# From the output projection to the first expert: slots, norm, router, top four, and the count of expert tasks

## The edit

- A raw slot of the projections is loaded again once its unit is split (`w_lo_ready`) instead of once it has been multiplied (`main_used`).
- `h2` holds only the normalised rows. The gain `ln1_g * (1 + sc2)` and the shift `ln1_b * (1 + sc2) + sh2` are held per channel on partitions, multiplied into the router's weights and applied on ScalarE when gathered tokens are copied out of PSUM, one ACTIVATE per 128 channels instead of two copies per 512.
- The first norm's own gain and shift of `x` (for the residual of the second norm) are done later on VectorE, in two operations a block instead of two operations after the normalising one.
- VectorE's order at the `w_o` columns is changed; three row broadcasts of 1 MB become small column loads.
- The router has its weights stationary (32 columns), sums in four groups of 32 partitions, and a second small product adds the groups up and turns them.
- The top four of both blocks are made together, and the one-hot masks in one operation over [2, 4, 32].
- Gate and up products of task 0 stand between the pieces of its gather; the side tables come behind them; the `b_down` products move from task 0 into task 1.
- Tasks 31 and on run singly, so that the number of tasks is 32 plus the further ones, not rounded up to an even number.

```diff
                 for u in range(4):
-                    sp.wait_ge(main_used, 4 * (GM + n) + u - 3)
+                    if n == 0:
+                        sp.wait_ge(main_used, 4 * GM + u - 3)
+                    else:
+                        sp.wait_ge(w_lo_ready, 4 * n + u - 3)
                     w = A["w_proj_a"] if u < 2 else A["w_proj_b"]
...
-                    sp.wait_ge(main_used, 4 * (GM + NPROJ + n) + u - 3)
+                    sp.wait_ge(w_lo_ready, 4 * (NPROJ + n) + u - 3)
...
             sp.wait_ge(res_done, 2 * NPROJ)
             ring_load(GU + 2, down_unit(0, 2))
-            sp.wait_ge(h2_done, 1)
             ring_load(GU + 3, down_unit(0, 3))
...
-            turns = sp.value_load(turns_i[0:1, 0:1], min_val=PAIRS - 1, max_val=PAIRS - 1 + EXTRA // 2)
-            with sp.Fori(0, turns) as q:
-                for m in range(2):
-                    turn_loads(q * 2 + (m + 1))
-            last = turns * 2 + 1
+            last = sp.value_load(turns_i[0:1, 0:1], min_val=1, max_val=EXTRA + 1) + (E - 2)
+            with sp.Fori(1, last) as X:
+                turn_loads(X)
...
-            pool.dma_start(bdown[:, :], A["b_down"][0]).then_inc(row_in["bdown"], 16)
-            pool.wait_ge(main_used, 4 * (GM + NPROJ))
-            pool.dma_start(g2_rows[:, :].rearrange("p (n f) -> p n f", n=4), mod_vector(3).partition_broadcast(E)
-                           ).then_inc(row_in["g2"], 16)
...
+            for col, src in ((sc2_col, mod_vector(2)), (sh2_col, mod_vector(1)), (ln1g_col, columns(A["ln1_g"][0, :])),
+                             (ln1b_col, columns(A["ln1_b"][0, :]))):
+                pool.dma_start(col[:, :].rearrange("p (n k) -> p n k", n=4), src.rearrange("n (p k) -> p n k", k=KPU)).then_inc(cols_in, 16)
             pool.dma_start(rw[:, :, :].rearrange("p (u k) e -> p u (k e)", k=KPU),
                            A["router_w"][0].rearrange("(u p k) e -> p u (k e)", k=KPU, p=P)).then_inc(row_in["rw"], 16)
             pool.dma_start(rb_row[:, :], A["router_b"][0:1, :]).then_inc(row_in["rb"], 16)
+            pool.dma_start(bdown[:, :], A["b_down"][0]).then_inc(row_in["bdown"], 16)
+            pool.wait_ge(main_used, 4 * (GM + NPROJ))
+            pool.dma_start(wide(g1_row, mod_vector(0)), mod_vector(0).partition_broadcast(P)).then_inc(row_in["g1"], 16)
+            pool.dma_start(g2_rows[:, :].rearrange("p (n f) -> p n f", n=4), mod_vector(3).partition_broadcast(E)
+                           ).then_inc(row_in["g2"], 16)
+            pool.wait_ge(mT_done, 2 * NPROJ)
+            for name, dst in (("ln1g", ln1g), ("ln1b", ln1b)):
+                pool.dma_start(dst[:, :], A[name.replace("ln1", "ln1_")][0, :].partition_broadcast(P)).then_inc(row_in[name], 16)
...
+            pe.wait_ge(cols_made, 1)
+            pe.wait_ge(row_in["rw"], 16)
+            pe.wait_ge(row_in["rb"], 16)
+            for k in range(KD):
+                pe.matmul(bank[0:1, 7, 0:E], shift_col[:, k:k + 1], rw[:, k, :], start=(k == 0), stop=False)
+            pe.matmul(bank[0:1, 7, 0:E], ones[0:1, 0:1], rb_row[:, :], start=False, stop=True).then_inc(shift_done, 1)
+
             pe.wait_ge(res_done, 2 * NPROJ)
-            for tb in range(TB):
-                pe.wait_ge(h2_done, tb + 1)
+            pe.wait_ge(shift_copied, 1)
+            for tb in range(TB):
                 for b in range(4):
+                    if b % 2 == 0:
+                        pe.wait_ge(h2_done, 2 * tb + b // 2 + 1)
                     for i in range(4):
                         k = 4 * b + i
                         last = T(bank[:, 4 * tb + b, i * P:(i + 1) * P], h2[:, tb, k * P:(k + 1) * P])
                     last.then_inc(h2T_done, 1)
+            pe.wait_ge(rw_scaled, 1)
+            pe.wait_ge(fold_made, 1)
             for tb in range(TB):
                 pe.wait_ge(h2T_copied, 4 * (tb + 1))
...
                 for k in range(KD):
...
+                    q = k % 4
+                    last = pe.matmul(bank[q * E:(q + 1) * E, 4 * tb, 0:P], rw[:, k, :], h2T[:, k, tb * P:(tb + 1) * P],
+                                     start=(k < 4), stop=(k >= KD - 4))
+                last.then_inc(logitT_done, 1)
+            for tb in range(TB):
+                pe.wait_ge(logitT_copied, tb + 1)
+                pe.matmul(bank[:, 1, tb * E:(tb + 1) * E], logitT[:, tb, :], fold[:, :], start=True, stop=False)
+                pe.matmul(bank[:, 1, tb * E:(tb + 1) * E], ones[0:1, :], shift_row[:, :], start=False, stop=True).then_inc(logit_done, 1)
+
+            pe.wait_ge(mask_done, 1)
+            pe.matmul(bank[:, 1, 2 * E:3 * E], tri_excl[:, :], mask[:, 0, :], start=True, stop=True)
+            pe.matmul(bank[:, 1, 3 * E:4 * E], ones[:, :], mask[:, 0, :], start=True, stop=False)
+            pe.matmul(bank[:, 1, 3 * E:4 * E], tri_excl[:, :], mask[:, 1, :], start=False, stop=True).then_inc(pos_done, 1)
+
...
+            def gather_one(g, pieces):
+
+                for b in pieces:
+                    if b == 0:
+                        pe.wait_ge(sel_ready, g + 1)
+                    pe.wait_ge(tok_copied, g * 4 + b)
+                    for c in range(4 * b, 4 * b + 4):
+                        for tb in range(TB):
+                            last = pe.matmul(bank[:, 7, (c % 4) * SLOTS:(c % 4 + 1) * SLOTS], h2[:, tb, c * P:(c + 1) * P],
+                                             sel[:, tb, 0:SLOTS], start=(tb == 0), stop=(tb == TB - 1))
+                    last.then_inc(gathered, 1)
...
                 if odd:
                     pe.wait_ge(tok_b_ready, g)
+                    if gather is gather_one:
+                        pe.wait_ge(gu_copied, X)
                 else:
-                    pe.wait_ge(tok_a_copied, g * 4)
+                    pe.wait_ge(tok_copied, g * 4)
                 for u in range(GUP):
                     gate_and_up(X, odd, u)
                     if u == 0:
                         turn_gate_up(X - 1)
+                    if biases:
+                        bias(2 * u)
+                        bias(2 * u + 1)
                     if scatters:
                         scatter(X - 2, u)
                     if odd and u >= 2:
...
+            gather(0, [0, 1], (6, 7))
+            pe.wait_ge(tok_copied, 1)
+            gate_and_up(0, 0, 0)
+            gather(0, [2], (6, 7))
+            pe.wait_ge(tok_copied, 2)
+            gate_and_up(0, 0, 1)
+            gather(0, [3], (6, 7))
+            over_count()
+            pe.wait_ge(tok_copied, 3)
+            gate_and_up(0, 0, 2)
+            over_rank()
+            pe.wait_ge(tok_copied, 4)
+            gate_and_up(0, 0, 3)
+            over_spreads()
             pe.wait_ge(combT_copied, 1)
             pe.wait_ge(bdown_scaled, 1)
-            pe.wait_ge(tok_a_copied, 4)
-            for u in range(GUP):
-                gate_and_up(0, 0, u)
-                for i in (2 * u, 2 * u + 1):
-                    tb, n = i // 4, i % 4
-                    if i == 0:
-                        pe.wait_ge(tables_done, 1)
-                    if i >= 2:
-                        pe.wait_ge(bias_copied, i - 1)
-                    pe.matmul(bank[:, 5 + i % 2, :], combT[:, tb * P:(tb + 1) * P],
-                              bdown[:, n * COLS:(n + 1) * COLS], start=True, stop=True).then_inc(bias_done, 1)
+            pe.wait_ge(tables_done, 1)
+            turn(1, 1, False, 1, biases=True)
             pe.wait_ge(bias_copied, GU)
-            turn(1, 1, False, 1)
-            turns = pe.value_load(turns_i[0:1, 0:1], min_val=PAIRS - 1, max_val=PAIRS - 1 + EXTRA // 2)
-            with pe.Fori(0, turns) as q:
+            singles = pe.value_load(turns_i[0:1, 0:1], min_val=1, max_val=EXTRA + 1)
+            with pe.Fori(0, FULL) as q:
                 turn(q * 2 + 2, 0, True, q + 2)
                 turn(q * 2 + 3, 1, True, q + 2)
-            last = turns * 2 + 1
+            turn(E - 2, 0, True, PAIRS)
+            with pe.Fori(0, singles) as i:
+                turn(i + (E - 1), 1, True, i + PAIRS, gather_one)
+            last = singles + (E - 2)
...
+            def token_piece(dst, src, b):
+
+                for c in range(4):
+                    k = 4 * b + c
+                    last = act_.activation(dst(k), src[:, :, c, :], ACT.Identity, scale=gain_col[:, k:k + 1], bias=shift_col[:, k:k + 1])
+                last.then_inc(tok_copied, 1)
...
+            def w_lo_of(n, u):
+                if n < NPROJ:
+                    w_lo_part(4 * (NPROJ + n) + u)
+
+            def residual(n, tb):
+
+                t = zG[:, tb, D + n * COLS:D + (n + 1) * COLS]
+                cols = slice(n * COLS, (n + 1) * COLS)
+                chain(dve.scalar_tensor_tensor(out=t, in0=g1_row[:, cols], scalar=1.0, in1=bank[:, 2 * (n % 2) + tb, :],
+                                               op0=ALU.add, op1=ALU.mult))
+                dve.scalar_tensor_tensor(out=x[:, tb, cols], in0=x[:, tb, cols], scalar=ALPHA, in1=t,
```

(146 more changed lines are left out.)

165 lines of the change are left out of this document (50 added, 115 removed).

## What the kernel has to compute

```python
h = x * (1.0 + sc1) + sh1
mix = hybrid_mixer(h, ...)            # ends with merged = sig(g_a)*(y_a @ w_proj_a) + sig(g_b)*(y_b @ w_proj_b); merged @ w_o
x = layer_norm(ALPHA * x + (1.0 + g1) * mix, ln1_g, ln1_b)
h = x * (1.0 + sc2) + sh2
logits = h @ router_w + router_b
top_v, top_i = lax.top_k(logits, 4)
top_w = softmax(top_v)
combine = sum(one_hot(top_i, 32) * top_w[..., None], axis=-2)
for e in range(32):
    g = minimum(h @ w_gate[e] + b_gate[e], 7.0)
    u = clip(h @ w_up[e] + b_up[e], -7.0, 7.0)
    act = g * sigmoid(1.702 * g) * (u + 1.0)
    out = out + combine[..., e:e + 1] * (act @ w_down[e] + b_down[e])
x = layer_norm(ALPHA * x + (1.0 + g2) * out, ln2_g, ln2_b)
```

## Baseline

| | before |
|---|---|
| median of 3 runs | 1970.68 us (1968.21 to 1972.89) |
| profiled execution, its own time | 1967.64 us |
| its span in the trace | 1965.9 us |
| TensorE (PE) busy | 1797.8 us, 91% of the span |
| VectorE (DVE) busy | 811.6 us, 41% |
| ScalarE (ACT) busy | 289.6 us, 15% |
| loads of `w_down` units (4 a task) | 136, of 1024 KB |

### Profiler output for the unedited kernel

How to read it: one execution, slowest core, us unless ns; L and a number is a source line. 1 busy time by engine, 2 the same in 40 slices (tenths; PEclk the granted TensorE clock), 3 DMA queues, 4 the chain that set the end, 5 groups by cost and what they waited for, 6 DMA issues and landing times.

```text
span 1965.9 us, 21447 instructions
## 1 busy us (share of the span) xinstructions
PE 1797.8 (91%) x7667; PEld 882.2 (45%) x7667; DVE 811.6 (41%) x1156; ACT 289.6 (15%) x535; POOL 41.3 (2%) x58
## 2 busy tenths in 40 slices
PE   1199999999999999878999999999999999999994
PEld 1144444544444687666443344443344443334441
DVE  6843434143231355655234433433433324433337
ACT  1000000010021333222111111110111111111111
POOL 4000000000000003000000000000000000000000
PEclk7589999999998999887999999999999999999997
DMA  9988888676843457661999999999999999999993
GB/s 381 416 320 308 309 299 301 232 292 233 329 150 104 138 175 256 220 251 62 383 420 421 422 421 422 422 422 421 422 421 422 422 422 421 422 421 422 422 396 128
DMA packets 133955, 652.21 MB, mean 332 GB/s; under 512 B 12338, under 2 KB 13674, under 8 KB 68610
## 3 DMA queue, kind: packets, MB, share of 16 engines
q1 hardware_dynamic: 128352, 641.77, 82.0%
q0 software_dynamic: 1664, 6.62, 1.1%
q10 hardware_dynamic: 3906, 3.37, 0.5%
HBM read 649.59 MB, written 2.13 MB: 332 GB/s over the span
## 4 chain that ended last, share of the span: by engine, by line
PE 77%; DMA 14%; DVE 6%; issue 1%; ACTq 1%; ACT 0%; SPq 0%; DVEq 0%
PE bank L626 26%; PE bank L890 19%; DMA late<-in_w_up 11%; PE bank L937 9%; PE bank L869 7%; PE bank L924 3%; PE bank L755 3%; PE bank L757 3%; PE bank L756 2%; DVE acc L1237 2%; PE bank L579 2%; DMA raw<-in_w_ada 2%; DMA raw<-in_w_o 1%; PE bank L700 1%; PE bank L698 1%
## 5 line engine op out<-in xcount | busy, mean ns | idle before, releaser
L626 PE MATMUL bank<-raw,hT 128*128 128x512 f32 x1152 | 504.3, 600 | 1.9 <-DVE hT L1261 1.9
L1566 DVE SCALAR_TENSOR_TENSOR out_acc<-bank,comb,out_acc 128x512 f32<-128x512 f32 x272 | 191.4, 745 | 438.2 <-PE bank L924 438.2
L626 PEld LDWEIGHTS bank<-raw,hT 128*128 128x128 f32 x1152 | 221.7, 193 | 279.2 <-issue 278.9
L1237 DVE SCALAR_TENSOR_TENSOR acc<-raw,condT,acc 128x2048 f32<-128x2048 f32 x96 | 225.4, 2351 | 219.8 <-DMA raw<-in_w_ada 217.1
L937 PE MATMUL bank<-late,act 128*64 128x512 f32 x1088 | 257.9, 605 | 2.0 <-DVE act L1584 2.0
L890 PE MATMUL bank<-raw,tok_b 128*64 128x512 f32 x816 | 186.4, 598 | 0.7
L890 PE MATMUL bank<-raw,tok_a 128*64 128x512 f32 x816 | 184.7, 595 | 0.0
L869 PEld LDWEIGHTS bank<-sel,h 128*128 128x128 f32 x1152 | 135.3, 194 | 40.9 <-issue 40.9
L869 PE MATMUL bank<-sel,h 128*128 128x128 f32 x1152 | 148.2, 283 | 0.0
L937 PEld LDWEIGHTS bank<-late,act 128*64 128x64 f32 x1088 | 69.4, 137 | 126.5 <-issue 124.4
L890 PEld LDWEIGHTS bank<-raw,tok_a 128*64 128x64 f32 x816 | 56.9, 137 | 113.7 <-issue 113.7
(11 more groups left out here) (266 smaller groups left out, 1343.0 us busy)
## 6 DMA issues: line engine op xcount, KB each, us to landing
late<-in_w_down SPq DMA_DIRECT2D x136, 1024.0 KB, 21.3
raw<-in_w_gate SPq DMA_DIRECT2D x102, 1024.0 KB, 20.3
raw<-in_w_up SPq DMA_DIRECT2D x102, 1024.0 KB, 22.4
raw<-in_w_ada SPq DMA_DIRECT2D x96, 1024.0 KB, 7.1
raw<-in_w_in SPq DMA_DIRECT2D x72, 1024.0 KB, 5.1
late<-in_w_gate SPq DMA_DIRECT2D x34, 1024.0 KB, 20.2
late<-in_w_up SPq DMA_DIRECT2D x34, 1024.0 KB, 22.3
raw<-in_w_o SPq DMA_DIRECT2D x16, 1024.0 KB, 5.2
```

Of the source, the lines that this page charges most:

```text
L626: last = pe.matmul(bank[:, banks[tb], :], lhsT[:, u * KPU + kk, tb * P:(tb + 1) * P], raw[2 + u][:, kk, :], start=(u == 0 and kk == 0), st ...
L1237: return dve.scalar_tensor_tensor(out=dst, in0=flat(slot), scalar=condT[:, k], in1=dst, op0=ALU.mult, op1=ALU.add).then_inc(done, 1)
L1566: dve.scalar_tensor_tensor(out=o, in0=bank[:, banks[half], :], scalar=comb[:, tb, bass.ds(X, 1)], in1=o, op0=ALU.mult, op1=ALU.add).then_i ...
```

## Forecast, written ahead of the run

It took the expert tasks to be bound by weight DMA and, before them, a serial passage with DMA nearly idle. From 1970.7 us, 25 us for the passage and 30 us for an empty task gave 1916 us, range 1900 to 1949 us.

## Timing with the edit

Run time went down by 3.3%.

| | before | after |
|---|---|---|
| median | 1969.45 us (1967.64 to 1972.89, 4 runs) | 1903.35 us (1901.99 to 1904.78, 4 runs) |
| ratio | | 0.967, 95% interval 0.9649 to 0.9692 |
| span of the profiled execution | 1965.9 us | 1902.9 us |
| loads of `w_down` units | 136 (34 tasks) | 132 (33 tasks) |

The account below looks back on a forecast made before the run.

Parts of the forecast that it names:

- the stage between the projections and the first expert: Serial passage with DMA nearly idle, up to the ring's first released buffer: gains less 2 us given back, 25 us in sum.
- The frame: Expert tasks are bound by weights; shortening the nearly idle DMA passage before them should move the end by as much.
- Projections: TensorE's 13.9 us of waits for low parts: earlier loads, fewer broadcasts and the new order save about 8 us.
- Norm and transposes: VectorE's making of h2, which TensorE waits 16.4 us for: one operation per half saves about 8 us.
- Router: Router's product, 6.96 us for the second block alone: quarters, less the fold, save 2 us in all.
- Top four: Chain from the logits to the selection: the joint top four makes it about 3 us shorter.
- gather cut open: Gather of 8.48 us: first gate and up products pass half, side tables leave the path, saving about 6 us.
- Given back: Biases moved into task 1 and ScalarE's finer copies cost 2 us.
- The empty task: End of the expert tasks: one further task, likelier than two, drops an empty one, 30 us; two would drop nothing.

## Looking back

### Why the prediction was right in its sum, and where its steps were off

The forecast was 1916 us, from 25 us for the stage between the projections and the first expert and 30 us for an empty task. The measured time is 1903.35 us: 66 us less than before, not 55. **The main cause is the shorter stage ahead of the experts: with the change's new stage but the pairs of tasks and the addresses of before, the kernel took 1933.45 us against 1969.81 us, 36.4 us of the 66.** A task is the work of one expert on up to 64 tokens, with 12 units of weights of 1 MB that come through a ring of 12 buffers. The empty task that is gone is worth 16 to 17 us, and a change of address that nobody meant 11 to 14 us.

**The frame held: the time is set by when the stream of weights starts.** It was said that the passage with idle DMA ends only when the first buffer is released, and that what shortens it moves the end. The first buffer is released 44.6 us earlier (882.3 against 926.9 us), and task 12 still comes 33.4 us earlier. Ahead of that release DMA stood still for 31 us before, in two stretches, and for 9 us after. That the tasks are bound by DMA from 950 us on was only half right: up to about 1293 us in the kernel before, two tasks take 57.7 us, which TensorE sets (busy 299.95 of the 300 us from 1000 us on) while it eats up the ring's lead; only then do they take 59.7 us, which are 24 units of 1024 KB at 422 GB/s. The page hides this, since DMA is at share 1.01 in both.

**Projections, 8 us forecast, 17 measured.** From the start of their first to the end of their last product they take 183.4 instead of 202.4 us, of which 1.8 us are the address (185.2 us at the old one). The 8 us were taken from TensorE's waits of 13.9 us for low parts. 12.0 us of these went, and their price in the clock was left out: around these waits the granted clock lay at the lower level, 1.2 GHz, for 13.7 us in all before and for 3.4 us after. Windows before (length, busy us of TensorE, of its weight loads, of VectorE, ScalarE and GpSimd, then granted clock, DMA share, GB/s), and the same stretch after:

```profile
800.00:820.00 20.00, 14.85 (x58) 11.64 (x57) 11.42 (x7) 3.83 (x2) 0.00 (x0) 0.91 0.39 138
820.00:840.00 20.00, 18.02 (x72) 14.23 (x71) 13.05 (x10) 5.75 (x3) 0.00 (x0) 0.91 0.49 158
```

```profile
800.00:820.00 20.00, 20.00 (x89) 16.37 (x88) 12.79 (x10) 5.91 (x4) 0.00 (x0) 1.00 0.54 188
```

At the lower level 28 products started 0.43 us apart before, and 8 of them 0.42 us after, where 0.23 us is the rule; that is some 4 us, an estimate from these spacings. The early release of the raw slots, one of the named reasons, gives nothing that a run can show: with it undone alone the kernel took 1904.13 us and the projections the same 183.4 us. What remains as the cause of fewer waits are the row broadcasts (two fewer, and two of them later), beside which `w_o` units took 15.9 us to land instead of 7.4, and three VectorE operations of 2.29 us on rows; they were not run apart.

**Norm and transposes, 8 us forecast, 12 measured.** From the first residual to the end of the transposes 23.7 us became 11.8. VectorE wrote `h2` in three operations of 1.35, 2.30 and 3.67 us a block; now it takes two of 1.2 us, and transposes start after the first.

**Router, 2 us forecast, 8.5 measured (11.8 to 3.3 us).** This term was off by a factor of four. The old router had 128 columns to load for 32 to multiply; the new one has 32 columns to load and four groups side by side. With one group instead of four the products took 7.11 instead of 1.94 us at the same granted clock, so the groups give 5.2 us of it. The clock gives another 3.3 us. The forecast read the 6.96 us of the second block as the price of its products, but the first block's 16 products took 3.69 us. Before, the chain and the windows of the first and of the second block:

```profile
892.18 3.69 PE bank L831 x32
```

```profile
892.50:895.80 3.30, 3.30 (x30) 3.26 (x30) 0.40 (x1) 0.32 (x1) 0.00 (x0) 1.00 0.00 0
896.40:903.30 6.90, 6.90 (x33) 6.84 (x33) 3.97 (x19) 1.67 (x3) 0.00 (x0) 0.50 0.00 0
```

The two blocks' products ran at the two levels of the clock, 2.4 and 1.2 GHz. At the higher one, both together are 7.4 us (an estimate, twice 3.69), and the exchanged operands in one group took 7.11 us: the exchange by itself gives about 0.3 us.

**Top four, 3 us forecast, 2.6 measured; gather cut open, 6 forecast, 6.2 measured.** From the logits to the selection 7.6 us became 5.0, from there to the first released buffer 15.3 became 9.1. The second half of the gather is not gone from TensorE, only behind that release, and is counted in the next term.

**Given back, 2 us forecast, 11 measured.** This is how much longer TensorE takes from the first released buffer to the turning of task 1, which is when it transposes that task's gate-and-up result (64.0 instead of 52.8 us). The products with `b_down` make the turn of task 1 37.9 us long instead of 30.1, and without them the kernel took 1895.83 us, 7.5 us less. But they are moved and not new: before, they stood in task 0 and took 7.6 us there. What is new stands in their place there: the second half of the gather (3.7 us), the side tables (2.7 us), and a wait of 2.9 us for the tokens of task 1 (`tok_b`), since the first norm's rows, now done later on VectorE, must be ready before ScalarE's copy for task 1. After that wait eight gate and up products took 6.12 us, which elsewhere take 3.58 us, with the granted clock at the lower level for most of them (0.66 from 900 to 910 us). So of 48 us that were gained up to the first buffer, some 37 reached the stream. No run took these pieces apart.

**The empty task, 30 us forecast, 16 to 17 measured.** That there is one further task, and not two, was right. Wrong was to price it as 12 MB at the stream's rate. An odd count needs single turns, and these cost more than turns of a pair. The stretch of the kernel after from the turning of task 30 to that of task 31 (window with columns as above), and its gather products and its wait:

```profile
1789.00:1828.00 39.00, 35.13 (x187) 16.34 (x186) 10.97 (x21) 8.51 (x22) 0.00 (x0) 0.96 1.01 426
```

```profile
L916 PE MATMUL bank<-sel,h 128*128 128x64 f32 x64 | 8.0, 278 | 0.0
L927 PE MATMUL bank<-late,tok_b 128*64 128x512 f32 x18 | 5.8, 782 | 3.9 <-ACT tok_b L1050 3.9
```

It takes 38.3 us, where a pair's longer turn takes 33.0 and its shorter one 25.9. A gather of one task (64 columns) takes 8.0 us and one of two tasks 8.2 us, so a single turn pays the whole gather alone; and the next gate products wait 3.9 us for the copies that the next task's tokens go through, since there is no task between. With the turn of the one before and the one after, the last three periods are 29.4, 38.3 and 32.0 us. With pairs at the same addresses the last four periods were 25.9, 33.0, 25.9 and 32.2 us and the kernel took 1919.20 us. So 117.0 us became 99.7 us, 17.3 us less, where the missing period alone would be 30 us or so. The last turn still makes a gather, from 1835.0 to 1852.9 us, for a task that does not exist; in pairs the last turn does so too.

**Not foreseen at all: the rate of the stream.** The forecast took 419 GB/s for both kernels. The kernel after had 427, because the removal of a tile of 4 bytes (`turns_f`, which takes 32) moved all tiles of the later phase by 32 bytes, from 32 beyond a multiple of 64 bytes onto one. With 32 unused bytes put back and nothing else, the stream went back to 421 to 422 GB/s and the time from 1903.35 to 1914.19 us. Why the stream minds is open: packets into the six buffers that never moved slowed as much as those into the six that did (309.7 to 313.7 ns, and 309.0 to 313.9 ns, each packet put to the load that lands next). The line that would have raised the question stands in the kernel's list of tiles, outside what the diff above shows, and in no profile.

The sum came out near by luck, because errors went both ways: the stage gave 36 instead of 25 us and the address 11 that nobody had counted, while the empty task gave 16 to 17 instead of 30.

### What to carry to other kernels

When work is taken out of a loop that is bound by a stream, price the turns that are left and not the bytes: here dropping 12 units of 1 MB, 29.5 us of stream, gave 16 to 17 us because the single turns at the end were longer. A full DMA share says nothing of who sets the pace; the period from one task to the next does, as it changed from 57.7 to 59.7 us in the middle of a stage that looks the same in every slice. A price that is read from a trace holds for the clock it was taken at: the router's 16 products of the first block took 3.69 us at one level and the same for the second block 6.96 us at the other. And when a change adds or drops any tile, compare the start addresses of the ones behind it: two kernels whose later tiles lie 32 bytes apart differed by 10.8 us.

### What the runs showed of the hardware

- With the tiles of the later phase 32 beyond a multiple of 64 bytes (from the start of the kernel's memory) the weight stream ran at 421 to 422 GB/s, with them on one at 427: the kernel before, pairs of tasks again and one unused tile on one side (three traces), and the kernel after, late release of the raw slots, one router group, no products with `b_down` and pairs at the new address on the other (five). The mean 8 KB packet took 313.8 against 309.4 ns. The address of the written buffer alone doesn't explain it: only six of the ring's twelve had moved, and packets into the other six slowed as much (309.7 to 313.7 ns). Which tile matters, and whether 64 bytes is the step that counts, was not tried.
- The same shift changed the spacing of the projections' products from 0.228 to 0.232 us. The Trainium skill, "SBUF — State Buffer", section "Operand start alignment", asks for a multiple of the element size and says of this rule "This is about legality, not speed". Both addresses here are multiples of 4; no run here tried one that is not.
- 32 fp32 products of 128 columns with 32 stationary columns each took 7.11 us in one group of 32 partitions and 1.94 us spread over four, both at a granted clock of 1.00.
- 16 fp32 products with 128 stationary and 32 moving columns took 3.69 us at a granted clock of 1.00 and 6.96 us at 0.50.
- A gather product with 64 moving columns took 278 ns a record, one with 128 columns 282 to 284 ns: a whole gather took 8.0 instead of 8.2 us, so halving the columns saved almost nothing.
